# Moving the GLA sum-of-squares matmul, and bringing RMSNorm work on x forward, in a two-layer hybrid encoder

### What is the reference?

```python
# x: (8, 2048, 1024) float32, layer 0
h = rmsnorm(x, norm_w[0, 0])
proj = h @ w_in_even[0]
g_q, g_k, g_v, g_r, g_a, f_q, f_k, f_v, f_f = _split(proj, EVEN_SIZES)
out_a = gla_mixer(g_q, g_k, g_v, g_r, g_a, ...)     # 4 heads, chunks of 64 frames
out_b = fox_mixer(f_q, f_k, f_v, f_f + fox_b_f[0])  # 8 heads, causal softmax with forget gate

def gla_mixer(q, k, v, r, a_low, w_a_up, b_a, norm_w):
    ...
    log_a = jax.nn.log_sigmoid((a_low @ w_a_up + b_a).astype(f32)) / GLA_GATE_TAU
    cum = jnp.cumsum(log_a, axis=2)
    total = cum[:, :, -1]
    k_dec = kc * jnp.exp(total[:, :, None] - cum)
    inc = jnp.einsum('bcshk,bcshv->bchkv', k_dec, vc)
    # state = exp(total) * state + inc, chunk after chunk
    o = jnp.einsum('bcthk,bchkv->bcthv', qc, states).reshape(B, T, GLA_HEADS, GLA_DV)
    o = o * lax.rsqrt(jnp.mean(o * o, axis=-1, keepdims=True) + NORM_EPS)
    o = o.reshape(B, T, GROUP_WIDTH) * norm_w
    return o * jax.nn.silu(r)
```

### What does the change do?

On TensorE: in a GLA step the matmul that sums the squares of an earlier block's head (`gla_sum`) stands behind the next tile's decay sums and keys instead of ahead of them; in the first block, the transposes of tiles 4 and 5 stand between the heads of r; FoX's first score matmuls no longer wait for the last GLA root. On ScalarE: tiles 4 and 5 are squared and rooted before the first gates, tile 12 inside block 1's gates, and tiles 13 to 15 behind block 1's SiLUs, with their common root where it was; the logarithm of FoX's denominators stands one step later. On VectorE: the third weight cast and the scaling of tiles 4 and 5 stand ahead of block 0's q. On the DMA queues: the norm's weight row, broadcast to 128 partitions, is loaded by SyncE's queue behind x's second tile instead of by ScalarE's queue at the start.

```diff
--- before.py
+++ after.py
@@ -420,8 +420,10 @@
 
             x_tile(0)
             raw_half(0)
-            for tt in range(1, 4):
-                x_tile(tt)
+            x_tile(1)
+            norm_w(wpr0, 0, 0, "wpr")
+            x_tile(2)
+            x_tile(3)
             raw_half(1)
             raw_half(2)
             for tt in range(4, 8):
@@ -755,10 +757,12 @@
                     r_head(n, 0)
                 r_head(n, 1)
                 if n == 0:
+                    pre_tile(4)
                     r_head(0, 2)
+                    pre_tile(5)
                     r_head(0, 3)
-                    for tt in range(4, 8):
-                        pre_tile(tt)
+                    pre_tile(6)
+                    pre_tile(7)
                 else:
                     cum_transposes(n - 1)
                     if n + 1 < NB:
@@ -775,11 +779,12 @@
             for tt in range(NT):
                 gla_inc(tt, 0)
                 gla_inc(tt, 1)
+                if tt + 1 < NT:
+                    gla_tri(tt + 1)
+                    gla_k(tt + 1)
                 if tt >= 4:
                     gla_sum(tt - 4, tt)
                 if tt + 1 < NT:
-                    gla_tri(tt + 1)
-                    gla_k(tt + 1)
                     gla_v(tt + 1)
                 else:
                     fox_proj(0, 0)
@@ -810,7 +815,6 @@
                     pe.wait_ge(S["E2"], NT)
                     pe.wait_ge(S["S32"], 128)
                     pe.wait_ge(S["oe"], 32)
-                    pe.wait_ge(S["gln"], 16)
                 p = hp % 2
                 ins = e.matmul(banks[b][:, c0:512], lhsT=ka[p][0:65, hl, tok(kt)], rhs=qa[p][0:65, hl, qb * 512 + c0:(qb + 1) * 512], start=True, stop=(not diag))
                 if diag:
@@ -1149,21 +1153,34 @@
                 act.wait_ge(s_wf[i], 16)
                 e.activation(out=wh(*WHALF[i])[:, 0:896], in_=wraw[i][:, 0:896], func=AF.Copy).then_inc(S["wca"], 1)
 
-            def x_in(n):
-                if n < 2:
-                    for tt in range(4 * n, 4 * n + 4):
-                        act.wait_ge(s_x0[tt], 16)
-                        pre_squares(0, 0, tt, x_tm[:, tt, :], junk0[tt % 2])
-                        pre_root(0, 0, tt, tt + 1)
-                        if tt == 0:
-                            cast_half(0)
-                    return
-                act.wait_ge(s_x[n], 64)
-                for tt in range(4 * n, 4 * n + 4):
-                    pre_squares(0, 0, tt, x_tm[:, tt, :], junk0[tt % 2])
-                pre_root(0, 0, 4 * n, 4 * n + 4)
-
-            e.dma_start(out=wpr0, in_=nw_d[0:1, :].broadcast_to([128, D])).then_inc(S["wpr"], 16)
+            def square(tt):
+                if tt < 8:
+                    act.wait_ge(s_x0[tt], 16)
+                else:
+                    act.wait_ge(s_x[tt // 4], 64)
+                pre_squares(0, 0, tt, x_tm[:, tt, :], junk0[tt % 2])
+
+            def decay_and_forget(n):
+                act.wait_ge(S["gp"], 7 * n + 3)
+                act.wait_ge(S["gcon"], 2)
+                if n:
+                    act.wait_ge(S["scan"], n)
+                e.activation(out=lf, in_=banks[2][0:8, :], func=AF.Exp, scale=-1.0, bias=fbf_p[:, :]).then_inc(S["gf"], 1)
+                act.wait_ge(S["gf"], n + 1)
+                e.activation(out=lf, in_=lf, func=AF.Ln, bias=1.0).then_inc(S["lf1"], 1)
+                if n == 1:
+                    square(12)
+                act.wait_ge(S["ap"], n + 1)
+                if n:
+                    act.wait_ge(S["L"], n)
+                e.activation(out=E4, in_=two(0), func=AF.Exp, scale=-1.0).then_inc(S["tE"], 1)
+                act.wait_ge(S["tE"], n + 1)
+                e.activation(out=L_all[:, 4 * n:4 * n + 4, :].rearrange("p a b -> p (a b)"), in_=E4, func=AF.Ln, bias=1.0).then_inc(S["L"], 1)
+
+            def silu(n, hd):
+                act.wait_ge(S["gp"], 7 * n + 4 + hd)
+                e.activation(out=mixT[:, hd, blk(n)], in_=banks[RBANK[4 * n + hd]][:, :], func=AF.Silu).then_inc(S["gr"], 1)
+
             e.dma_start(out=idf[:, :], in_=consts_d[0:8, 0:8]).then_inc(S["small"], 16)
             e.dma_start(out=wa_f[0:17, :], in_=wa_aug_d[:, :]).then_inc(S["small"], 16)
             e.dma_start(out=fbf_p[:, :], in_=fbf_d[:, :]).then_inc(S["small"], 16)
@@ -1171,32 +1188,31 @@
             act.wait_ge(S["warm"], 1)
             e.activation(out=ys0[:, :], in_=ys0[:, :], func=AF.Square).then_inc(S["warm"], 1)
             act.wait_ge(S["warm"], 2)
-            x_in(0)
-            cast_half(1)
-            cast_half(2)
+            for tt in range(6):
+                square(tt)
+                pre_root(0, 0, tt, tt + 1)
+                if tt == 0:
+                    cast_half(0)
+                if tt == 3:
+                    cast_half(1)
+                    cast_half(2)
             for n in range(NB):
-                act.wait_ge(S["gp"], 7 * n + 3)
-                act.wait_ge(S["gcon"], 2)
-                if n:
-                    act.wait_ge(S["scan"], n)
-                e.activation(out=lf, in_=banks[2][0:8, :], func=AF.Exp, scale=-1.0, bias=fbf_p[:, :]).then_inc(S["gf"], 1)
-                act.wait_ge(S["gf"], n + 1)
-                e.activation(out=lf, in_=lf, func=AF.Ln, bias=1.0).then_inc(S["lf1"], 1)
-                act.wait_ge(S["ap"], n + 1)
-                if n:
-                    act.wait_ge(S["L"], n)
-                e.activation(out=E4, in_=two(0), func=AF.Exp, scale=-1.0).then_inc(S["tE"], 1)
-                act.wait_ge(S["tE"], n + 1)
-                e.activation(out=L_all[:, 4 * n:4 * n + 4, :].rearrange("p a b -> p (a b)"), in_=E4, func=AF.Ln, bias=1.0).then_inc(S["L"], 1)
+                decay_and_forget(n)
                 if n == 0:
-                    x_in(1)
+                    for tt in (6, 7):
+                        square(tt)
+                        pre_root(0, 0, tt, tt + 1)
                 for hd in range(4):
-                    act.wait_ge(S["gp"], 7 * n + 4 + hd)
-                    e.activation(out=mixT[:, hd, blk(n)], in_=banks[RBANK[4 * n + hd]][:, :], func=AF.Silu).then_inc(S["gr"], 1)
+                    silu(n, hd)
+                    if n == 1 and hd >= 1:
+                        square(12 + hd)
                 act.wait_ge(S["scan"], n + 1)
                 e.activation(out=cum8[:, blk(n)], in_=ftmp[n % 2][0:8, :], func=AF.Copy, scale=8.0).then_inc(S["cum8"], 1)
-                if n + 2 < NB:
-                    x_in(n + 2)
+                if n == 0:
+                    for tt in range(8, 12):
+                        square(tt)
+                if n < 2:
+                    pre_root(0, 0, 8 + 4 * n, 12 + 4 * n)
             act.wait_ge(S["ct"], NB)
             e.activation(out=ncum_p[:, :], in_=banks[7][:, 0:128], func=AF.Copy, scale=-1.0).then_inc(S["ncum"], 1)
 
@@ -1294,7 +1310,7 @@
                 if K in B0 and K:
                     b = B0.index(K) - 1
                 if K >= B0[1]:
-                    if K - B0[b + 1] == 5:
+                    if K - B0[b + 1] == 6:
                         fox_ln(b)
                     if K - B0[b + 1] == 7:
                         fox_inv(b)
@@ -1541,13 +1557,14 @@
                     cast_half(0)
             x_evac(3)
             cast_half(1)
+            cast_half(2)
             dve.wait_ge(S["small"], 64)
             e.tensor_copy(out=wa_b[0:17, :], in_=wa_f[0:17, :]).then_inc(S["gcon"], 1)
             dve.wait_ge(S["small"], 64)
             e.tensor_scalar(out=fbf_p[:, :], in0=fbf_p[:, :], scalar1=-1.0, scalar2=None, op0=ALU.mult).then_inc(S["gcon"], 1)
             for n in range(NB):
                 t0 = 4 * n + 4
-                if n and n + 1 < NB:
+                if n + 1 < NB:
                     pre_scale(0, 0, t0, PL[0, 0, t0])
                     pre_scale(0, 0, t0 + 1, PL[0, 0, t0 + 1])
                 for pr in range(2):
@@ -1556,8 +1573,6 @@
                 dve.wait_ge(S["gp"], 7 * n + 3)
                 dve.wait_ge(S["preset"], 1)
                 e.tensor_copy(out=a_aug[0:16, blk(n)], in_=banks[2][32:48, :]).then_inc(S["ga"], 1)
-                if n == 0:
-                    cast_half(2)
                 dve.wait_ge(S["lf1"], n + 1)
                 e.tensor_scalar(out=lf, in0=lf, scalar1=-1.0, scalar2=None, op0=ALU.mult).then_inc(S["lf2"], 1)
                 dve.wait_ge(S["lf2"], n + 1)
@@ -1569,9 +1584,6 @@
                     dve.wait_ge(S["scan"], n)
                 e.tensor_tensor_scan(out=ftmp[n % 2][0:8, :], data0=ones8, data1=lf, initial=(0.0 if n == 0 else ftmp[(n - 1) % 2][0:8, 511:512]),
                                      op0=ALU.mult, op1=ALU.add).then_inc(S["scan"], 1)
-                if n == 0:
-                    pre_scale(0, 0, t0, PL[0, 0, t0])
-                    pre_scale(0, 0, t0 + 1, PL[0, 0, t0 + 1])
                 if n + 1 < NB:
                     x_evac(t0)
                     pre_scale(0, 0, t0 + 2, PL[0, 0, t0 + 2])
```

### What does the profiler show before the change?

One profiled execution on the slowest core, in us unless ns is written; L12 is line 12 of the kernel. 1 busy time (PEld: TensorE's weight loads), 2 busy tenths in 40 slices (PEclk: granted clock), 3 DMA queues, 4 the chain that ended last, 5 costly groups with the idle time before them and its releaser, 6 DMA issues.

```text
span 1803.0 us, 25402 instructions; the slowest of 8 cores (1796.0 to 1803.0 us)
## 1 busy us (share of the span) xinstructions
PE 1635.3 (91%) x8408; PEld 768.3 (43%) x8408; DVE 798.3 (44%) x1066; ACT 870.7 (48%) x1630; POOL 94.9 (5%) x100
## 2 busy tenths in 40 slices
PE   4797789998899999999999987886799999999998
PEld 2343344443444444444444444443344444444443
DVE  4557665453762241431523157574694133141322
ACT  4645579998762251431514356768694122131321
POOL 0100000000020000000000010101000000000000
PEclk9899999999999999999999999897899999999999
DMA  8999999999999453463544000002424454454642
GB/s 241 136 121 103 138 127 108 108 141 157 150 176 229 159 176 142 153 219 141 173 168 161 24 1 1 1 0 94 132 86 147 162 190 161 152 198 148 202 152 105
DMA packets 81328, 242.73 MB, mean 135 GB/s; under 512 B 7713, under 2 KB 52018, under 8 KB 62642
## 3 DMA queue, kind: packets, MB, share of 16 engines
q1 hardware_dynamic: 32416, 186.19, 31.0%
q0 software_dynamic: 48448, 54.37, 26.1%
q10 hardware_dynamic: 338, 0.54, 0.1%
HBM read 272.87 MB, written 61.34 MB: 185 GB/s over the span
## 4 chain that ended last, share of the span: by engine, by line
PE 75%; ACT 9%; DVE 7%; issue 6%; DMA 2%; ACTq 0%; DVEq 0%; SPq 0%
PE psum L927 25%; PE psum L896 22%; PE psum L832 3%; PE psum L1010 3%; PE psum L815 3%; PE psum L706 3%; ACT arena L1129 2%; PE psum L693 2%; PE psum L634 2%; PE psum L960 2%; PE psum L974 2%; PE psum L870 2%; PE psum L724 1%; ACT arena L1315 1%; DVE arena L1521 1%
## 5 line engine op out<-in xcount | busy, mean ns | idle before, releaser
L896 PE MATMUL psum<-hT,wbuf 128*128 128x512 bf16 x2048 | 447.6, 380 | 1.7 <-DVE arena L1719 1.7
L927 PE MATMUL psum<-wbuf,mixT 128*128 128x512 bf16 x2048 | 443.3, 379 | 0.0
L927 PEld LDWEIGHTS psum<-wbuf,mixT 128*128 128x128 bf16 x2048 | 200.4, 98 | 241.6
L896 PEld LDWEIGHTS psum<-hT,wbuf 128*128 128x128 bf16 x2048 | 199.8, 98 | 239.5 <-issue 3.2
L1742 DVE TENSOR_TENSOR mixT<-ftmp 128x512 bf16<-128x512 f32 x256 | 176.3, 692 | 245.8 <-ACT ftmp L1336 245.7
L1336 ACT ACTIVATE ftmp<-psum 128x512 f32<-128x512 f32 x256 | 152.0, 597 | 261.6 <-PE psum L896 257.7
L1282 ACT ACTIVATE arena<-psum,ncum_p 128x512 bf16<-128x512 f32 (+1 forms) x320 | 171.6, 659 | 10.2 <-PE psum L817 5.9
L832 PE MATMUL psum<-arena,x_tm 128*128 128x512 bf16 (+1 forms) x320 | 111.5, 349 | 12.9 <-ACT arena L1282 7.5
L870 PE MATMUL psum<-wbuf,mixT 128*128 128x512 bf16 x512 | 118.9, 389 | 1.4 <-issue 1.4
L1353 ACT ACTIVATE arena<-psum 128x512 bf16<-128x512 f32 x32 | 19.1, 597 | 199.7 <-PE psum L927 199.7
L1727 DVE TENSOR_TENSOR arena<-psum,arena 128x512 f32<-128x512 f32 x32 | 22.1, 692 | 199.6 <-ACT arena L1353 199.6
(11 more groups left out here) (187 smaller groups left out, 1843.3 us busy)
## 6 DMA issues: line engine op xcount, KB each, us to landing
wbuf<-wsb SPq DMA_DIRECT2D x139, 1024.0 KB, 5.9
wsb<-w_up POOLq DMA_DIRECT2D x16, 1024.0 KB, 48.2
wsb<-w_dn POOLq DMA_DIRECT2D x16, 1024.0 KB, 51.5
x_tm<-x SPq DMA_DIRECT2D x28, 512.0 KB, 16.6
xsp<-x_tm SPq DMA_DIRECT2D x15, 512.0 KB, 12.1
x_tm<-xsp SPq DMA_DIRECT2D x15, 512.0 KB, 13.6
wsb<-w_in POOLq DMA_DIRECT2D x7, 1024.0 KB, 39.0
out<-x_tm POOLq DMA_DIRECT2D x12, 512.0 KB, 7.3
```

Of the source, the lines that this page charges most:

```text
L896: ins = e.matmul(banks[(2, 0, 1)[f % 3]][:, :], lhsT=wb(i)[:, c, tok(f % 4)], rhs=hT[:, c, blk(n)], start=(c == 0), stop=(c == 7))
L927: ins = e.matmul(banks[4 + t4][:, :], lhsT=uT[:, f, tok(t4)], rhs=wb(i)[:, f8, :], start=(fg == 0 and f8 == 0), stop=(fg == 3 and f8 == 7))
```

### What were the times without the change?

| | |
|---|---|
| median of 3 runs | 1801.74 us (1801.29 to 1803.66) |
| profiled execution, its own time | 1804.58 us |
| its span, slowest core | 1803.0 us (cores 1796.0 to 1803.0) |
| TensorE busy (PE) | 1635.3 us, 91% |
| ScalarE busy (ACT) | 870.7 us, 48% |
| VectorE busy (DVE) | 798.3 us, 44% |
| mean granted TensorE clock | 0.968 to 0.970 of full |
| PE busy, 40 to 60 us / 60 to 80 us / 80 to 100 us | 14.94 / 15.52 / 17.98 us |
| PE busy, 140 to 160 us / 180 to 200 us | 15.29 / 16.10 us |

### What happened to the run time?

The kernel now needs 1.3% less time.

| | before | after |
|---|---|---|
| median of the runs | 1801.74 us | 1780.95 us |
| ratio after to before, 95% interval | | 0.9865 (0.9831 to 0.9899) |
| span of the slowest core | 1803.0 us | 1779.1 us |
| TensorE busy | 1635.3 us | 1617.2 us |
| mean granted clock of the cores | 0.968 to 0.970 | 0.972 to 0.977 |

The change made the kernel faster by 1.35%, which is 24.3 us of 1801.74 us (interval 18.2 to 30.4 us). The forecast was 15.3 us, with 21.2 us at the far end of its range. The sign was right and the gain by this ratio was larger than the range allowed for, though its interval still holds the 21.2 us. By the two medians of the table alone the gain is 20.8 us, just inside the range.

The account below looks back on a forecast made before the run. The prediction took TensorE's idling between short dependent pieces in the GLA and input stages as the limit, set by whichever wait ends last. Gains of 10 + 2.3 + 3 = 15.3 us gave 1786.5 us, range 1780.5 to 1793.0 us.

Parts of the forecast that it names:

- The GLA step: GLA loop, tiles 4 to 14: a step of 6.89 us shrinks by 0.9 us in each of 11 steps, about 10 us.
- The new period: GLA loop: VectorE's gapless 5.91 us of work plus a hand-over sets a step of about 6.0 us.
- The sum should find its square ready: GLA step: behind the decay sums and keys, the sum of squares no longer waits 1.57 us for ScalarE's square.
- The input stage: Before the GLA loop: 2.3 us from two tiles taken ahead plus about 3 us from block 2's root.
- The root of block 2: Input stage: VectorE's 8.26 us wait loses three of four squares of 1.04 us, saving about 3 us.
- The two tiles taken ahead: Input stage: at 1.63 us of ScalarE time per tile, block 1's projections gain 3.3 us, 2.3 us after a deduction.
- the late norm weights: Input stage: later weights hold the first scaling; with tiles 4 and 5 scaled ahead of q, 1 us is taken off.
- count nothing for FoX: FoX: the later logarithm and the removed wait were given no gain.
- FoX's removed wait for the last GLA root: FoX's first score matmuls: dropping this wait was counted as nothing.
- The other side: Late weights hold four tiles several us, TensorE's lower clock comes oftener in GLA: about 1806 us; slower by over 0.2%: 0.02.

### Why was the prediction right in sign and too small?

**Main cause.** The kernel is faster mainly because, in the gated linear attention (GLA) loop on TensorE, the matmul that sums the squares of a head no longer holds the next tile's decay sums and keys while it waits for ScalarE. With that reorder alone the loop took 87.4 us instead of 100.9 us and the kernel as a whole took 0.991 (0.9881 to 0.9939) of its time before. With the matmul put back in the changed kernel the loop took 100.0 us instead of 87.2 us, and the median core's span grew by 12.1 us in the profiled executions and by 10.6 us by the medians over several executions.

**The GLA step was named rightly and sized too small.** The prediction said that a step would shrink by 0.9 us, from 6.89 us to about 6.0 us, in 11 steps: 10 us. The loop won 13.7 us, 1.25 us a step. Two things were mis-sized, the period before and the period after.

- The step before was taken from one undisturbed stretch, 6.89 us. The 11 steps took 78.8 us on the core that was read, 7.16 us each. Two of them took 8.33 and 7.64 us. The remaining steps are also a little longer than the one read: with the sum put back in the changed kernel four cores ran the 11 steps wholly at full clock, in 76.9 us, 6.99 us each. So by this comparison about 2 us of the 78.8 us is the lower clock. In the longest step the keys' eight matmuls, which take 1.03 us at full clock, show this:

```profile
164.67 0.38 PE L681 MATMUL psum<-arena,cb 128*128 128x512 bf16 x1 [2.05 <-ACT arena L1234]
...
165.23 1.87 PE L624 MATMUL psum<-wbuf,hT 128*128 128x256 bf16 x8
```

Ahead of them TensorE had idled 2.05 us. That wait alone does not decide it: on core 5 of the same kernel the same wait of 2.05 us was followed by eight such matmuls in 1.03 us, and the clock fell in two other steps. The view by stretches gives the granted clock (the third number from the end, as a share of 2.4 GHz; it is a mean over two levels, 1.2 and 2.4 GHz), first that stretch before, then the loop with the sum moved alone:

```profile
164.00:171.00 7.00, 6.33 (x28) 3.17 (x28) 4.09 (x10) 2.59 (x6) 0.00 (x0) 0.76 1.00 98
```

```profile
130.00:197.00 67.00, 61.24 (x459) 30.72 (x456) 55.86 (x145) 42.74 (x102) 5.86 (x7) 1.00 1.06 108
```

The low level is gone there, on all eight cores, and no step took more than 6.33 us. The Trainium skill, "TensorE: Matmul & The Clock Gate", section "Back-to-back issue gap", gives for a matmul of N columns taken alone a gap of N/1.2 ns at the low clock and N/2.4 + 2.5 ns at the high one, and for a sustained stream of 512-column ones about 131 ns each. The changed kernel's trace agrees with the formula for the high clock and not with the 131 ns: eight 512-column matmuls went from 136.65 to 138.37 us, 0.215 us each.

- The new period was put at 6.0 us, by VectorE's 5.91 us of work and a hand-over added. The changed kernel's 11 steps took 64.7 us, 5.88 us each, most of them 5.84 us. There is no hand-over to add: VectorE's next chain starts at 141.13 us and the multiply ahead of it began at 140.52 us with 0.69 us, so they overlap by 0.08 us.

By these figures the terms add up: 1.1 us for the steps before that were longer than 6.89 us at full clock, 1.9 us for the lower clock, and 1.3 us for a new period of 5.88 instead of 6.0 us, on top of the 9.8 us of the forecast, make the 14.1 us between 78.8 and 64.7 us.

**"The sum should find its square ready" was wrong.** The sum still waits in each step, 0.43 us in most and 0.25 to 0.86 us over all on core 0, and the period came out near the forecast all the same. Behind it is a loop through two engines: TensorE's FoX values, ScalarE's copy of them (0.60 us), two copies of the GLA outputs (0.66 us), the square (0.64 us), then the sum and the next values. Timeline of the changed kernel on core 0:

```profile
134.52 0.60 ACT L1264 ACTIVATE x_tm<-psum 128x512 bf16<-128x512 f32 x1 [1.07 <-PE psum L695]
...
135.01 0.66 ACT L1241 ACTIVATE x_tm<-psum 128x256 f32<-128x256 f32 x2
...
135.54 0.64 ACT L1250 ACTIVATE arena<-mixT 128x512 bf16<-128x512 f32 x1
...
136.44 0.38 PE L683 MATMUL psum<-arena,cb 128*128 128x512 bf16 x1 [0.43 <-ACT arena L1250]
...
136.65 1.89 PE L636 MATMUL psum<-wbuf,hT 128*128 128x512 bf16 x8
...
138.37 1.89 PE L695 MATMUL psum<-wbuf,hT 128*128 128x512 bf16 x8
...
140.20 0.29 PE L675 MATMUL psum<-arena 64*128 64x64 bf16 x8
```

From the start of the outputs at 134.35 us to the same point at 140.20 us is 5.85 us, and ScalarE's three pieces lie on it. VectorE is full in the same step. Which of the two would bind first if the other were relieved was not tried.

**The input stage: 5.3 us forecast, 6.5 us measured, 5.8 us with that part alone, and much of the agreement is luck.** The forecast was idle time of TensorE. From the first projections to the first values of GLA the stage went from 83.1 to 76.8 us by the median core, and TensorE's idle time in it only from 13.2 to 10.7 us. The other 3.8 us are matmuls that took less time: TensorE stood at the lower clock for 17.1 us of that stretch before and 6.8 us after, and it is 6.8 us with the input part alone too. The same stretch on the slowest core of each kernel (the first number behind the comma is TensorE's busy time, the third from the end the granted clock):

```profile
26.83:109.84 83.01, 69.99 (x363) 32.32 (x364) 43.60 (x50) 49.29 (x81) 7.59 (x10) 0.90 0.91 147
```

```profile
27.59:103.85 76.26, 65.11 (x356) 31.31 (x364) 43.61 (x50) 49.23 (x80) 7.59 (x10) 0.96 0.95 156
```

The prediction had no term for the clock of this stage. That the shorter waits keep the clock up there was not tried by itself.

The root of block 2 was forecast at 3.1 us, by three squares fewer ahead of it. VectorE's wait for it shrank by 3.2 us (8.26 to 5.09 us), and TensorE's wait for the tile scaled with it by 3.2 us as well: this term arrived. First before, then after:

```profile
78.21 0.61 PE L589 MATMUL psum<-cb,arena 128*128 128x128 bf16 x8 [3.47 <-DVE arena L1521]
```

```profile
74.62 0.61 PE L591 MATMUL psum<-cb,arena 128*128 128x128 bf16 x8 [0.30 <-DVE arena L1537]
```

The two tiles taken ahead were forecast at 3.3 us less 1 us for the late norm weights; block 1's projections started 3.2 us earlier. The late weights cost almost nothing: the first scaling had to wait until 18.75 us instead of 10.19 us, but ScalarE takes x's third tile only at 19.93 us, and by the median core the first projections started at 26.4 us against 26.3 us. That reasoning took off 1 us too much. But only 0.4 us of the lead was left when block 2's projections started (68.87 against 69.29 us). After the change TensorE waited inside block 1 for the tiles of block 2, where it had not waited before:

```profile
54.59 0.61 PE L591 MATMUL psum<-cb,arena 128*128 128x128 bf16 x8 [2.36 <-DVE arena L1537]
55.78 0.98 PE L591 MATMUL psum<-cb,arena 128*128 128x128 bf16 x8 [0.59 <-DVE arena L1537]
```

Before, block 1's first sixteen projection matmuls ran for the most part at the lower clock (6.47 us, against 3.61 us after), and behind them those tiles were ready. So the lead of block 1 ran into the next wait and was gone. In block 2 the kernel after then met the full clock where the kernel before had met the lower one: its r heads ahead of the last transposes took 3.63 us instead of 5.69 us, while in block 1 they took 5.21 us instead of 3.63 us. The stretches, first before (block 2), then after (block 2 and block 1):

```profile
81.00:93.00 12.00, 11.68 (x58) 5.36 (x59) 6.84 (x9) 5.31 (x7) 0.83 (x1) 0.77 1.02 102
```

```profile
77.00:87.00 10.00, 9.22 (x57) 4.80 (x59) 7.16 (x9) 5.20 (x7) 0.83 (x1) 1.00 1.04 104
58.00:65.00 7.00, 6.67 (x32) 2.94 (x32) 4.95 (x5) 4.63 (x6) 0.00 (x0) 0.67 1.03 165
```

**The step that failed most plainly was to count nothing for FoX.** The prediction gave no reason for it. The diff puts the logarithm of the softmax denominators behind one more exponential. Done alone, that made FoX 195.2 us instead of 198.3 us, 3.1 us of the 3.2 us that this stage gave in the whole change. The wait was there to be read before the result: ScalarE stood 6.7 us in 7 waits at the logarithm, and TensorE 7.5 us in 15 waits at the exponentials' results; with the logarithm moved alone these are 2.6 and 5.0 us. The prediction looked at neither. Counting nothing for FoX's removed wait for the last GLA root was right: two kernels that differ only in it and in the logarithm both took 22.8 us, on six cores of eight, from the last values to the end of GLA, and FoX took 195.3 us with the logarithm moved alone and 195.3 us with the wait removed too.

**What was given back.** Behind the GLA loop FoX's key weights come by a load that is issued when the last keys' matmul has ended. In the kernel after TensorE reaches the matmuls that need it before it has landed:

```profile
203.84 0.63 PE L683 MATMUL psum<-arena,cb 128*128 128x512 bf16 x1
...
206.29 3.43 PE L708 MATMUL psum<-hT,wbuf 128*128 128x512 bf16 x8 [1.82 <-DMA wbuf<-wsb]
```

The load was issued at 189.07 us, landed at 206.05 us and was in use at 206.29 us. Six of the eight cores waited for it, 0.8 to 2.8 us, and none did before. It is the load that is slower: by the median core it took 16.6 us from issue to landing, against 12.2 us before, while TensorE needed it 14.4 to 16.0 us after the issue, against 13.9 us on four cores and 17.2 us on four before. Why it takes longer was not tried. That stretch took 25.8 us instead of 25.0 us, and 23.0 us in the two kernels that had the new input stage with the old loop. The load is not the whole of it: of the cores after the change that did not wait for it one took 22.8 us at a granted clock of 1.00 and one 23.7 us at 0.93, and the six that waited took 24.3 to 26.5 us at 0.87 to 0.94.

**The other side did not come.** The prediction's strongest way to a slower kernel was late weights holding the first tiles by several us and more of the lower clock in GLA. The first projections moved by 0.1 us. In the loop the lower clock came once on seven cores and twice on one before, and on none after.

**What stays open.** The 1.9 us from the first output projection to the end are in the traces and no run isolates them. Behind the GLA loop the length of the stretch goes with the granted clock and the weight load, and so does the 2.0 us that the new input stage alone wins there; what puts a core at the one clock or the other was not tried.

The Trainium skill, "Perfetto Trace Analysis", section "Optimization Strategy", advises to find the gaps on the busiest engine within one regime of the kernel and what ends them. This case agrees: TensorE is 91% busy over the span, and nearly the whole of the loop's gain, 12.5 of 13.5 us with the reorder alone, came out of one wait of 17.8 us in an 82 us stretch.

### What carries over to other kernels?

When an in-order engine waits for a slow helper, put work that depends on neither ahead of the waiting instruction; here moving one matmul behind eleven others (the next tile's decay sums and keys, about 1.2 us of work) was worth 13.5 us over 11 steps. Size such a gain by the whole loop, not by its cleanest step: total the wait over all steps and take their mean period, since one step can be shorter than the rest. Keep what the lower clock adds (about 2 us here) as a term of its own, since it did not come on every core. A gain that matches its forecast can still be made of something else: look whether it is idle time or the clock that went. A line of the diff that only shifts one instruction by one step deserves its own look at the waits of its group: 3 us hung on one digit here.

### What did the runs show of the hardware that was not expected?

- In the GLA loop matmuls at the lower granted clock (eight 256-column ones in 1.87 us instead of 1.03 us) came only in kernels in which TensorE idled 1.4 to 2.05 us a step ahead of the sum. But the same idle times did not always bring it: with the sum put back in the changed kernel four of eight cores (one of them with 17.5 us of such waits in 11 steps) kept a granted clock of 1.00 through the loop. With the idle time cut to at most 0.9 us a step it stayed at 1.00 on all cores of both kernels.
- Where one VectorE instruction directly follows another with no wait, the profile has the second start about 0.08 us before the first one's end, so a full engine's period, counted to the end of its last instruction, comes out too long: 5.91 us by the first estimate, 5.84 us in most measured steps.
- A 512 KB load of the norm's weights moved from the front of one DMA queue to the fourth place of another put the first scaling at 18.75 us instead of 10.19 us, and the first projections moved by 0.1 us only, since ScalarE takes x's third tile only at 19.93 us.
- The same 1 MB weight load, issued at the same point of the program, took 12.2 us from issue to landing by the median core before, 12.4 and 12.7 us with the old loop behind the new input stage, 15.5 us with the new loop alone and 16.6 us with the whole change.
